# Chunk states chained over every fourth chunk, with a second fold, and scores three groups ahead of values

## The edit

The scores run three groups ahead of the values, with a fourth buffer pT; the w_o rows have one buffer in place of two. Behind the first fold, a second one (fold4) adds to each fourth chunk's sum that of the chunk two before it (or behind it, backward), scaled by A64, which is now computed in c1: GpSimd does it for the columns 0 to 7 of each direction and VectorE for 8 to 15. The chain has 31 steps with the power A128. Behind it GpSimd fills in, still in the attention stage, the states of the chunks between in two levels, for all columns. In c3 the odd fills and the waits for them are gone, and the pieces of Hs are copied at other groups.

```diff
-        LOOK = 2
+        LOOK = 3
...
-        s_fo = sem("s_fo")
...
-            wos = [sb(f"wos{i}", [128, 1024], F32, pb) for i in range(2)]
+            wos = sb("wos", [128, 1024], F32, pb)
+            pT.append(sb("pT3", [128, 2, 512], BF16, pb))
+            A128 = sb("A128", [128, 2, 2, 32], F32, pb)
+            fillP = sb("fillP", [128, (2048 - 512) // 4], F32, pb)
...
                     e.wait_ge(s_sc, n + 1)
-                    if n >= 3:
-                        e.wait_ge(s_pvB, n - 2)
-                    e.activation(out=pT[n % 3][:], in_=s_ps[n % 2][:], func=AF.Exp, scale=0.125).then_inc(s_ex, 1)
+                    if n >= 4:
+                        e.wait_ge(s_pvB, n - 3)
+                    e.activation(out=pT[n % 4][:], in_=s_ps[n % 2][:], func=AF.Exp, scale=0.125).then_inc(s_ex, 1)
...
             cf = [sb(f"cf{i}", [128, 2, 63, 4], F32, pc1) for i in range(2)]
-            fillC = sb("fillC", [128, (UDO - PSC - C1B - 2 * 2016 - 3520) // 4], F32, pc1)
...
                                     op=ALU.mult).then_inc(s_D, 1)
+            e.wait_ge(c_cm.sem, CM_Q8)
+            for dr in range(2):
+                for step in range(4):
+                    fold4(e, c_po, gf, 0, dr, step)
+            e.wait_ge(c_po.sem, c_po.n)
+
+        def gx4(c0, q, n, nq, swap=False):
+            return bass.AP(Gx, c0 * 64 + q + (32 if swap else 0), [[129 * 64, 128], [-32 if swap else 32, 2], [256, n], [1, nq]])
+
+        def a64_bc(a, q, n, nq):
+            return bass.AP(A64, a * 64 + q, [[128, 128], [32, 2], [0, n], [1, nq]])
+
+        CM_Q8 = 24
+
+        def fold4(e, cnt, buf, q0, dr, step):
+            q = 16 * dr + q0
+            b0, b1 = (b[:].rearrange("p c n q -> p (c n q)")[:, 0:496].rearrange("p (c n q) -> p c n q", c=2, n=31) for b in buf)
+            e.wait_ge(cnt.sem, cnt.n)
+            if step == 0:
+                cnt.up(e.tensor_tensor(out=b0, in0=gx4(2 + 4 * dr, q, 31, 8), in1=a64_bc(0, q, 31, 8), op=ALU.mult))
+            elif step == 1:
+                cnt.up(e.tensor_tensor(out=b1, in0=gx4(2 + 4 * dr, q, 31, 8, True), in1=a64_bc(1, q, 31, 8), op=ALU.mult))
+            elif step == 2:
+                cnt.up(e.tensor_tensor(out=b0, in0=b0, in1=b1, op=ALU.add))
+            else:
+                cnt.up(e.tensor_tensor(out=gx4(4, q, 31, 8), in0=b0, in1=gx4(4, q, 31, 8), op=ALU.add))
+
+        def dve_c1_a64(e):
+            for a in range(2):
+                c_cm.up(e.tensor_tensor(out=hp_[0][:, a, :], in0=A32[:, a, 1, :], in1=A32[:, a, 1, :], op=ALU.mult))
+                c_cm.up(e.tensor_tensor(out=hq_[0][:, a, :], in0=A32[:, 0, 0, :], in1=A32[:, 1, a, :], op=ALU.mult))
+            e.wait_ge(c_cm.sem, c_cm.n)
+            for a in range(2):
+                c_cm.up(e.tensor_tensor(out=A64[:, 0, a, :], in0=hp_[0][:, 0, :], in1=hp_[0][:, 1, :], op=ALU.subtract))
+                c_cm.up(e.tensor_tensor(out=A64[:, 1, a, :], in0=hq_[0][:, a, :], in1=hq_[0][:, a, :], op=ALU.add))
...
+                if v == 2:
+                    dve_c1_a64(e)
                 if 8 <= v < 24:
                     dve_c1_fold(e, 4 * (v // 8 - 1), 4, v % 8)
                 if v >= 24:
...
             for step in range(8):
                 dve_c1_fold(e, 14, 2, step)
+            for dr in range(2):
+                for step in range(4):
+                    fold4(e, c_cm, cf, 8, dr, step)
...
-                c_po.up(e.tensor_tensor(out=ctm[a][:], in0=A32[:, a, 1, :], in1=A32[:, a, 1, :], op=ALU.mult))
-                c_po.up(e.tensor_tensor(out=ctm[2 + a][:], in0=A32[:, 0, 0, :], in1=A32[:, 1, a, :], op=ALU.mult))
+                c_po.up(e.tensor_tensor(out=ctm[a][:], in0=A64[:, a, 1, :], in1=A64[:, a, 1, :], op=ALU.mult))
+                c_po.up(e.tensor_tensor(out=ctm[2 + a][:], in0=A64[:, 0, 0, :], in1=A64[:, 1, a, :], op=ALU.mult))
             own()
             for a in range(2):
-                c_po.up(e.tensor_tensor(out=A64[:, 0, a, :], in0=ctm[0][:], in1=ctm[1][:], op=ALU.subtract))
-                c_po.up(e.tensor_tensor(out=A64[:, 1, a, :], in0=ctm[2 + a][:], in1=ctm[2 + a][:], op=ALU.add))
-            for st in range(63):
+                c_po.up(e.tensor_tensor(out=A128[:, 0, a, :], in0=ctm[0][:], in1=ctm[1][:], op=ALU.subtract))
+                c_po.up(e.tensor_tensor(out=A128[:, 1, a, :], in0=ctm[2 + a][:], in1=ctm[2 + a][:], op=ALU.add))
+            for st in range(31):
                 b2 = st % 2
-                dd = (128 - 4 * st) * 64 + 16
-                h_in = bass.AP(Gx, 2 * st * 64, [[129 * 64, 128], [32, 2], [dd, 2], [1, 16]])
-                h_sw = bass.AP(Gx, 2 * st * 64 + 32, [[129 * 64, 128], [-32, 2], [dd, 2], [1, 16]])
-                h_out = bass.AP(Gx, (2 * st + 2) * 64, [[129 * 64, 128], [32, 2], [dd - 256, 2], [1, 16]])
+                dd = (128 - 8 * st) * 64 + 16
+                h_in = bass.AP(Gx, 4 * st * 64, [[129 * 64, 128], [32, 2], [dd, 2], [1, 16]])
+                h_sw = bass.AP(Gx, 4 * st * 64 + 32, [[129 * 64, 128], [-32, 2], [dd, 2], [1, 16]])
+                h_out = bass.AP(Gx, (4 * st + 4) * 64, [[129 * 64, 128], [32, 2], [dd - 512, 2], [1, 16]])
                 own()
-                c_po.up(e.tensor_tensor(out=v4(hp_[b2][:]), in0=h_in, in1=v4(A64[:, 0, :, :]), op=ALU.mult))
-                c_po.up(e.tensor_tensor(out=v4(hq_[b2][:]), in0=h_sw, in1=v4(A64[:, 1, :, :]), op=ALU.mult))
+                c_po.up(e.tensor_tensor(out=v4(hp_[b2][:]), in0=h_in, in1=v4(A128[:, 0, :, :]), op=ALU.mult))
+                c_po.up(e.tensor_tensor(out=v4(hq_[b2][:]), in0=h_sw, in1=v4(A128[:, 1, :, :]), op=ALU.mult))
                 own()
                 c_po.up(e.tensor_tensor(out=hp_[b2][:], in0=hp_[b2][:], in1=hq_[b2][:], op=ALU.add))
                 own()
                 c_po.up(e.tensor_tensor(out=h_out, in0=v4(hp_[b2][:]), in1=h_out, op=ALU.add))
-                if st % 3 == 1 and NC_A + st // 3 < 2 * NFC:
-                    pool_cast(e, NC_A + st // 3)
-            for k in range(2):
+                if st % 2 == 0:
+                    pool_cast(e, NC_A + st // 2)
+            for k in range(4):
+                for dr in range(2):
+                    q = 16 * dr + 4 * k
+                    own()
+                    c_po.up(e.tensor_tensor(out=fh[:], in0=gx4(4 * dr, q, 32, 4), in1=a64_bc(0, q, 32, 4), op=ALU.mult))
+                    c_po.up(e.tensor_tensor(out=fq[:], in0=gx4(4 * dr, q, 32, 4, True), in1=a64_bc(1, q, 32, 4), op=ALU.mult))
+                    own()
+                    c_po.up(e.tensor_tensor(out=fh[:], in0=fh[:], in1=fq[:], op=ALU.add))
+                    own()
+                    c_po.up(e.tensor_tensor(out=gx4(2, q, 32, 4), in0=fh[:], in1=gx4(2, q, 32, 4), op=ALU.add))
                 for rd in range(4):
                     f_in, f_sw, f_out = odd_aps(rd // 2, k, 32 * (rd % 2), 32)
...
-        ODD_G = (1, 2, 3, 4, 6, 7, 9, 10)
-
-        def pool_c3_odd(e, n, half):
...
         def hs_at(g):
-            return {0: range(4), 1: (4, 5), 2: (6, 7), 6: (8, 9), 7: (10, 11), 12: (12, 13), 13: (14, 15)}.get(g, ())
-
-        def hs_wait(e, i):
-            if i >= 8:
-                e.wait_ge(s_fo, 2 * (i // 4 - 1))
+            return {0: range(4), 1: (4, 5), 2: (6, 7), 4: (8, 9), 6: (10, 11), 8: (12, 13), 10: (14, 15)}.get(g, ())
 
...
-                if g in ODD_G:
-                    pool_c3_odd(e, *divmod(ODD_G.index(g), 2))
             pool_e_adds(e, "A", 0)
```

More of the change, by code:

```diff
@@ L1007, in build @@
         s_wo = sem("s_wo")
-        s_wos = [sem(f"s_wos{i}") for i in range(2)]
+        s_wos = sem("s_wos")
         s_evD = sem("s_evD")
         s_ao = [sem(f"s_ao{i}") for i in range(4)]
-        s_fo = sem("s_fo")
         psc = ExitStack()
@@ L1179, in pe_b @@
                         for chunk, cols_, o_ap, bank in pv_pieces(kind, d, r, b0, h):
-                            i = e.matmul(out=o_ap, lhsT=varr[d][p % 2][:, chunk, r, 2 * h:2 * h + 128], rhs=pT[m % 3][:, h, cols_],
+                            i = e.matmul(out=o_ap, lhsT=varr[d][p % 2][:, chunk, r, 2 * h:2 * h + 128], rhs=pT[m % 4][:, h, cols_],
                                          start=(h, bank) not in started, stop=False, skip_group_check=True)
@@ L1185, in act_b_wo_ld @@
         def act_b_wo_ld(e, n):
-            if n >= 2:
-                e.wait_ge(s_wo, n - 1)
-            e.dma_start(out=wos[n % 2][:], in_=w_o.ap()[n * 128:(n + 1) * 128, :]).then_inc(s_wos[n % 2], 16)
+            if n:
+                e.wait_ge(s_wo, n)
+            e.dma_start(out=wos[:], in_=w_o.ap()[n * 128:(n + 1) * 128, :]).then_inc(s_wos, 16)
         def act_b_wo(e, n):
-            e.wait_ge(s_wos[n % 2], 16 * (n // 2 + 1))
-            e.activation(out=wo[:, n, :], in_=wos[n % 2][:], func=AF.Copy, scale=cols[:, C_AG + n:C_AG + n + 1]).then_inc(s_wo, 1)
+            e.wait_ge(s_wos, 16 * (n + 1))
+            e.activation(out=wo[:, n, :], in_=wos[:], func=AF.Copy, scale=cols[:, C_AG + n:C_AG + n + 1]).then_inc(s_wo, 1)
         def act_b(e):
```

(8 more changed lines are left out.)

## The computation

```python
h = RMSNorm(x) * (1 + sc1) + sh1
q, k, v, u = split(h @ w_in)
attn = dilated_attention(rope(q), rope(k), v)   # windows (128,1), (512,4), (2048,16), 8 heads x 64
# S5, each direction: h[t] = a * h[t-1] + B u[t] (a complex, 64 states x 32 groups); y = Re(C h)
ssm = GLU(y_forward + y_backward + d_skip * u)
x = x + g1 * ([RMSNorm(attn) | RMSNorm(ssm)] @ w_o)
x = x + g2 * SwiGLU(RMSNorm(x) * (1 + sc2) + sh2)
y = RMSNorm(x)
```

## The kernel as it stood

| what | us |
|---|---|
| time, median of 3 runs | 2326.12 |
| the profiled execution: its time, and its span on the slowest core | 2334.41, 2332.9 |
| spans of the eight cores | 2311.3 to 2332.9 |
| busy over the span: PE, DVE, ACT, POOL | 2035.5, 1241.4, 1028.4, 836.4 |
| stage b, 844 to 1086: ACT, exponentials L1201 (x188 in the window) | 184.5 |
| stage b: DVE, masks L1237 (x189 in the window) | 137.0 |
| stage b: DVE, evictions L1227 and L1217 | 40.1, 31.3 |
| stage b: PE waits with ps_acc L1180 for masks | 54.1 |
| end of c1: POOL waits for DVE (cacc L1476) | 20.1 |
| stage c3 runs from about 1086 to about 1196 | 110 |

### Its profile

The page is one execution under the profiler, slowest core; times in us unless marked ns, Lnnn a source line. Parts: engine busy times, 40 slices in busy tenths (PEclk is TensorE's granted clock), DMA queues, the critical chain, the costliest instruction groups (busy, mean ns, idle before and its releaser), DMA issues.

```text
span 2332.9 us, 38620 instructions; the slowest of 8 cores (2311.3 to 2332.9 us)
## 1 busy us (share of the span) xinstructions
PE 2035.5 (87%) x12178; PEld 1009.5 (43%) x12178; DVE 1241.4 (53%) x2092; ACT 1028.4 (44%) x1375; POOL 836.4 (36%) x957
## 2 busy tenths in 40 slices
PE   1898967999996767776868999999999999999996
PEld 1554533444442344454633444444444444444442
DVE  5464355878885977788844334242433324243312
ACT  2775753234323568886644333342333334333311
POOL 0077692111135758888732212121211212121101
PEclk9999988999998989998978999999999999999998
DMA  9899984676687795875669616356371735534240
GB/s 289 274 297 283 304 292 137 157 224 199 181 244 233 215 225 143 194 166 150 182 154 203 169 46 210 98 180 146 100 202 53 203 94 186 139 116 139 65 142 37
DMA packets 245027, 412.20 MB, mean 177 GB/s; under 512 B 109184, under 2 KB 144768, under 8 KB 230688
## 3 DMA queue, kind: packets, MB, share of 16 engines
q1 hardware_dynamic: 219216, 307.08, 46.5%
q0 software_dynamic: 19424, 81.42, 12.2%
q10 hardware_dynamic: 6192, 21.22, 2.7%
HBM read 351.42 MB, written 88.08 MB: 188 GB/s over the span
## 4 chain that ended last, share of the span: by engine, by line
PE 59%; DVE 11%; issue 9%; POOL 9%; DMA 6%; ACT 4%; DVEq 0%; SPq 0%; ACTq 0%; POOLq 0%
PE ps_h L1987 26%; PE ps_h L2010 13%; PE ps_fr L1967 5%; PE pj_ps L752 5%; DMA wam<-waT 3%; POOL t L596 3%; ACT pT L1201 2%; POOL XY L596 2%; DMA W_s<-Wt 2%; DVE junkc L1446 2%; DVE pT L1237 1%; DVE t L943 1%; PE ps_acc L1180 1%; PE ps_fr L1955 1%; DVE t L950 1%
## 5 line engine op out<-in xcount | busy, mean ns | idle before, releaser
L1987 PE MATMUL ps_h<-h2T,w 128*128 128x512 bf16 x2256 | 502.4, 380 | 5.1 <-ACT h2T L2082 4.7
L1909 POOL TENSOR_TENSOR sacc<-sacc,sqr 128x512 f32<-128x512 f32 x160 | 202.6, 1266 | 798.5 <-ACT sqr L2026 790.1
L1987 PEld LDWEIGHTS ps_h<-h2T,w 128*128 128x128 bf16 x2256 | 220.9, 98 | 280.6 <-issue 19.8
L2195 DVE TENSOR_TENSOR actT<-ps_h,silu 128x512 bf16<-128x512 f32 x176 | 121.8, 692 | 410.1 <-PE ps_h L1987 295.1
L2010 PE MATMUL ps_h<-actT,w_b 128*128 128x512 bf16 x1408 | 305.2, 379 | 0.0
L2100 ACT ACTIVATE silu<-ps_h 128x512 f32<-128x512 f32 x176 | 104.8, 595 | 381.3 <-PE ps_h L1987 379.3
L752 PE MATMUL pj_ps<-xn,win_b 128*128 128x512 bf16 x1088 | 255.0, 386 | 0.7 <-DVE vo L963 0.2
L1201 ACT ACTIVATE pT<-ps_s 128x1024 bf16<-128x1024 f32 x192 | 188.5, 1025 | 49.3 <-PE ps_s L1151 48.3
L2010 PEld LDWEIGHTS ps_h<-actT,w_b 128*128 128x128 bf16 x1408 | 137.8, 98 | 166.1
L1180 PE MATMUL ps_acc<-pT,vd 128*128 128x128 bf16 (+1 forms) x1280 | 121.4, 236 | 56.0 <-DVE pT L1237 54.4
L752 PEld LDWEIGHTS pj_ps<-xn,win_b 128*128 128x128 bf16 x1088 | 107.0, 99 | 138.2 <-issue 22.2
(11 more groups left out here) (238 smaller groups left out, 3204.8 us busy)
## 6 DMA issues: line engine op xcount, KB each, us to landing
xt<-xothT SPq DMA_DIRECT2D x48, 1024.0 KB, 13.0
w<-w1b SPq DMA_DIRECT2D x141, 256.0 KB, 3.2
w<-w3b SPq DMA_DIRECT2D x141, 256.0 KB, 3.9
xt<-xaT SPq DMA_DIRECT2D x24, 1024.0 KB, 13.6
Uc<-Us SPq DMA_DIRECT2D x64, 256.0 KB, 4.3
y_out<-xq POOLq DMA_DIRECT2D x32, 512.0 KB, 5.3
wam<-waT ACTq DMA_DIRECT2D x30, 512.0 KB, 11.1
xq<-xres POOLq DMA_DIRECT2D x7, 2048.0 KB, 9.1
```

The lines of the kernel that those rows point to most:

```text
L1909: e.tensor_tensor(out=sacc[i % 2][:], in0=sacc[i % 2][:], in1=sqr[g % 2][:], op=ALU.add).then_inc(s_add, 1)
L1987: i = e.matmul(out=h_bank(tt, 2 * j + wi)[:], lhsT=w13[k % NW][:, wi, kc, :], rhs=h2T[:, kc, :], start=(kc == 0), stop=(kc == 7))
L2195: e.tensor_tensor(out=actT[:, j, :], in0=h_bank(tt, 2 * j + 1)[:], in1=silu[k % 2][:], op=ALU.mult).then_inc(s_act, 1)
```

## Measured

Change in run time: +0.64%.

The changed kernel took 2343.83 us (median of five runs, 2341.24 to 2347.6) beside 2333.88 us for the kernel before in the same comparison. The ratio is 1.0064, with a 95% interval of 1.005 to 1.0078: slower by some 15 us, where 15 us less was forecast.

What follows compares the result with a forecast made beforehand. It took VectorE to end the S5 sums and VectorE and GpSimd to limit attention; +7 (S5 sums) - 7 (attention) - 15 (S5 output) = -15 us, 2326 to 2311 us, 8 times in 10 between 2298 and 2326.

Steps and rivals of the forecast that it cites:

- S5 sums, forecast +7 us: S5 sums, ended by VectorE: second-fold operations add 6.6 us, small squared-power ones about 1; GpSimd's fold fits in idle time.
- The eight operations of the second fold: S5 sums: eight VectorE operations behind its last fold, 496 elements each, at 0.83 us, 6.6 us all on the path.
- its 20 us of idle time: S5 sums: GpSimd's own share of the second fold was said to fit in its 20 us of idle time.
- The eight small operations on VectorE for the squared power: S5 sums: eight small VectorE operations for the squared power add about 1 us.
- Attention, forecast -7 us: Attention: a third group of lead hides part of ScalarE's 38.3 us wait for scores; GpSimd caps the gain at about 10.
- The 229 us of the forecast: Attention: GpSimd would end some 10 us sooner, at 229 us from the stage's start.
- The way to a slower time that was named: Attention: fills of 6 us, not 5, beside masks add 24 us to GpSimd; 2334 us in all; no separate chance given.
- Output, forecast -15 us: S5 output: odd fills leave GpSimd, Hs copies stay and fill VectorE, so half of 30 us comes back.
- half of the 30 us between: S5 output: about eleven groups took 56 us where 11 x 2.35 is 26; half of that 30 us returns.
- The rest, forecast 0: Outside S5 sums, attention and S5 output: the rest of the kernel was said to be untouched.

## Looking back

### Why the prediction was wrong

The main cause of the slower time is the S5 sums: 112.4 us grew to 126.4. With that stage put back as it was, and the rest of the change kept, it took 112.5 us and the kernel fell from 1.0064 to 1.0020 of the time before, 10 of the 15 us. Attention, which GpSimd now ends, took 3.2 us more. Against the forecast, the largest gap is the output stage, 12 us.

**S5 sums, forecast +7 us, measured +14.0.** VectorE ends this stage, with reductions and, between and behind them, the first folds, which join the sums of neighbouring chunks. The eight operations of the second fold behind all that were priced at 6.6 us; the stretch behind the last reduction grew from 5.4 to 12.0 us, which is that. The rest was missed. It was said that GpSimd's share of the second fold fits into its 20 us of idle time. It fits, but it runs beside VectorE's first folds, and was put at nothing for them: one of these takes 1.53 us when it finds a GpSimd operation under way, and 0.67 when it does not. With the second fold left out on both engines, the part up to the last reduction fell by 3.6 us. The eight small operations on VectorE for the squared power, priced at 1 us, cost 3.7 (110.8 us up to the last reduction with them, 107.1 without): from the first to the last they took 2.7 us on three cores and 3.7 to 3.8 on the other five, since two or three of them took 0.9 to 1.1 us beside a GpSimd operation, where the others took 0.18 to 0.19. These three terms, 6.6 + 3.6 + 3.7, are the 14 us; the granted clock of TensorE, 0.93 in this stage before and 0.88 now, leaves nothing to explain.

**Attention, forecast -7 us, measured +3.2.** GpSimd works here on the states while VectorE runs masks and evictions, and the stage waits for both. The forecast was a gain from a longer lead of the scores, capped by GpSimd, which would end 10 us sooner, as 31 steps in place of 63 save more than 16 more fills cost. With scores only two groups ahead of the values, as before, and the rest of the change kept, that is about right: the chain took 92.3 us in place of 187.3 (95 saved; 90 forecast), the fills 80 us more (80 forecast), and GpSimd came to its last fill 229.3 us into the stage in place of 243.9, 14.6 sooner. (The 229 us of the forecast count from another start, some 6 us later, so that the like number is luck.)

The step that failed is that the lead of three groups was taken as a gain of the matmul side that costs GpSimd nothing. With it the chain took 105.0 us and the fills 84 us more than before, and GpSimd came to its last fill at 247.5 us, 14 us behind VectorE's last eviction, and ended the stage. In the kernel before with nothing but the lead of three and its buffers, evictions ended 18.8 us sooner, GpSimd 12.4 us later, and the kernel was 0.57% slower. The lead closes VectorE's gaps: its waits for exponentials fell from 37.4 to 18.8 us in the changed kernel, means over the cores.

The way to a slower time that was named, fills of 6 us in place of 5 beside the masks, came true in part: the fills that ended before VectorE's last eviction (17 to 22 of the 24) took 5.7 us each, where they took 4.9 with the lead of two, and those behind it, with no masks beside them, 3.1; over all 24 that is 5.0. Its sum lacked the chain, which lost more to the lead (12.7 us) than the fills did (4). With eight of the 24 fill groups back in the output stage, attention took 234.6 us in place of 249.9. The granted TensorE clock does not explain the stage: it was 0.96 before, 0.92 in the changed kernel and 0.90 with the lead of three alone, and VectorE's last eviction came the sooner the lower it was.

The trace thus agrees with the Trainium skill, "SBUF — State Buffer", section "SBUF: two separate sides", by which GpSimd and a VectorE operation with two inputs in SBUF take a port pair in turn and "the other fully blocks": the masks and folds have two such inputs, the reductions one, and only the former are slowed (a fold 0.67 to 1.53 us, the masks from 716 to 849 ns in the mean with larger GpSimd operations beside them). By the section "Who interferes with whom" there, a VectorE operation with at most one SBUF input outside its two-port modes does not contend; the reductions' 0.41 us beside a GpSimd operation agrees.

**Output, forecast -15 us, measured -2.8.** Two steps failed. The first eleven groups were said to take 56 us where they need 26 at the later pace of 2.35 us a group, and half of the 30 us between was to come back when GpSimd's fills leave the stage. But the output of the first group (the tile yv) is written only from 17.8 us into the stage, on all eight cores: the start-up of the pipeline, which the change shortens by 3 us at most. From there to the thirteenth, at 57.2 us, twelve groups take 39.4 us, 11 over the later pace and not 30. And the fills did not set the pace of most of them: from the fourth group to the tenth it was 3.29 us a group before and 3.35 after, with the fills gone. From the tenth to the thirteenth it fell from 3.48 to 2.56, and between the first and the fourth 2 us were lost. Putting eight of the odd fills back in that stage, with the copies of the states to the tile Hs at their old places, cost it only 3.7 us. In the chain of waits these copies on VectorE and ScalarE stand before and after (10.1 and 10.5 us in the mean over the cores); that they are the limit is read from the chain, not shown by a run.

**The rest, forecast 0.** Measured +0.2 us behind, +2.2 ahead, the latter scatter. The sum of the measured terms, 2.2 + 14.0 + 3.2 - 2.8 + 0.2 = 16.8 us, is the difference of the mean spans of the two profiled executions, and is near the ratio's 15 us.

### What to carry to other kernels

Work laid behind the last operation of the engine that ends a stage costs its full length; work given to an idle engine can cost the busy one something too, as GpSimd's share of the second fold cost VectorE's folds 3.6 us. Two engines that hamper each other have to be priced together: closing one's gaps can delay the other, as the lead of three did (18.8 us sooner on one side, 12.4 us later on the other), and a stage that waits for both ends with the later. Before work is moved out of a stage, look for the second engine on its chain of waits, and count groups from the trace, with the pipeline's start-up apart.

### What was new about the hardware

GpSimd's operations do not slow evenly beside a denser VectorE; some wait through several of its operations. An addition of 128 x 256 floats takes 0.72 us alone and took 4.06 us while VectorE ran masks and evictions without a gap. In that stretch a copy out of PSUM, with no input in SBUF, filled the 0.6 us between two pairs of masks, and the GpSimd operation did not end in it; it ended 0.66 us into the two evictions, with one input in SBUF each, that followed the second pair. It is not alone: in each of the eight cores of the changed kernel the longest GpSimd operation on the states took 3.6 to 4.2 us, and in the kernel before 2.1 to 3.1. It cuts the other way as well: VectorE's masks took 716 ns in the mean beside the chain's 64-element operations and 849 ns beside the fills of 256 (means over the cores, kernel before; 706 and 841 in the changed one).
